# Second projections with K above 1024: the high weight tile streams both activation halves as one 512-column matmul

## Chip, cores and metric

One Trainium2 chip, one of its cores. The metric is the device time of one execution in microseconds (us). The kernel is built once and run on the core; times of the kernel before are from three runs.

## What is computed

Two blocks are applied to x of shape (1, 256, 1024), all in float32. The first block is a mixer (causal convolution, a Mamba-2 scan, gates) and a gated feed-forward; the second has two layers, each a linear-attention mixer and a squared-ReLU feed-forward. The change touches only the last projection of the three feed-forwards:

```python
def ffn_sublayer(h, w_ffn_in, w_ffn_down):
    gate, up = jnp.split(h @ w_ffn_in, 2, axis=-1)
    return (jax.nn.silu(gate) * up) @ w_ffn_down          # (256, 2816) @ (2816, 1024)
...
        x = x + gate * ffn_sublayer(h, w_ffn_in[i], w_ffn_down[i])
...
def _sq_relu_mlp(h, w1, w2):
    a = jax.nn.relu(jnp.matmul(h, w1))
    return jnp.matmul(a * a, w2)                          # (256, 4096) @ (4096, 1024)
...
        x = _layernorm(DEEPNORM_ALPHA * x + _sq_relu_mlp(x, mlp_w1[i], mlp_w2[i]).astype(x.dtype), ln2_g[i], ln2_b[i])
```

## The kernel before

**Precision.** Activations are kept transposed, features on the partitions and the 256 tokens (T) along the free axis. Each float32 operand of a projection is split into two float32r parts, a high and a low one: w = whi + wlo, h = hh + hl. A product is then whi·hh + whi·hl + wlo·hh, three matmuls of 256 columns for each 128x128 tile of weights.

**Weights.** All projections form one stream of blocks. A block holds up to 8 tiles along K and 256 output columns, that is two "tiles" h = 0 and 1 of 128 output columns. SyncE loads block after block into a ring of four `raw` buffers (L449). ScalarE writes `whi` (`split_hi`, L482), then VectorE (in some sections GpSimd) writes `wlo` (`split_lo`, L492). whi and wlo have four slots each, so the split of a tile starts when TensorE has finished the tile four before it (`w_used`).

**TensorE.** `pe_block` (L596 to L636) does a block: for each h it issues for every K tile the matmul with hh (L629) and the one with hl (L630), waits for wlo, and issues the k matmuls with wlo (L633). All of them add into `acc[:, q, 0:T]`. acc is four PSUM banks of 512 float32 each; q is the bank, and a section's tiles use only its first 256 columns (a few matmuls of other sections write 258).

**The three long sections.** `ffn_down` has K = 2816 in chunks of 6, 6, 5, 5 tiles, `mlp2_0` and `mlp2_1` have K = 4096 in chunks of 8, 8, 8, 8. Each has 16 blocks, four for each pair of output tiles, so a pair of banks fills over four blocks while the other pair is emptied. The activations are `HIDH` and `HIDL`, 32 tiles of 256 columns each, 32 KB apart in each partition.

**The residual.** `residual` (L2162 to L2173) is VectorE's evacuation: one operation for each of the 8 output tiles adds the bank to X (L2169 for the two mlp2, L2171 with the gate for ffn_down), and then counts up `acc_free`. Engines work their own instructions in order; they are joined by semaphores only.

**The end of a section.** The norm that follows is begun early. With three blocks to go ScalarE squares finished parts of X (L858, or L816 in the last section) and VectorE prepares `GLO` (L895) and sums (L914, L937). TensorE then sums X and its squares (L717, L718 for the first six parts; L750, L759, or L844 and L848 in the last section, for the last two) and starts the next section's first tile on unnormed activations (`pe_early`, L730, L737). The last two parts of X, k = 6 and 7, come out of the section's last block.

Of the kernel before, what the change touches and what calls it, by code (L numbers as in the profile page):

```python
# [15 lines left out]
F32R = mybir.dt.float32r  # L16
# [4 lines left out]
P = 128  # L21
# [55 lines left out]
class Section:  # L77


    def __init__(self, name, src, nb, kts=(KT,), lo="vector"):  # L80
        self.name, self.src, self.nb, self.kts = name, src, nb, list(kts)
        self.lo = lo
        self.flat = False
        self.chunks = len(self.kts)


def program(nc, a, out):
# [46 lines left out]
    for k in ("conv_b", "conv_a", "xbc", "z", "g", "conv_out", "ssm_out", "w_out", "ffn_in", "ffn_down", "a_qkv", "mlp1_0",  # L134
              "mlp2_0", "mlp1_1", "mlp2_1"):
        SEC[k].flat = True
    EARLY = {"ffn": "ffn_in", "final": "a_qkv", "ln1_0": "mlp1_0", "ln2_0": "b_qk", "ln1_1": "mlp1_1"}
    NORM_OF = {s: n for n, s in EARLY.items()}
    MIX_LOAD = {("xbc", 4): 16, ("xbc", 6): 17, ("z", 6): 18, ("z", 7): 19}
# [65 lines left out]
    with ExitStack() as ctx:  # L205
# [45 lines left out]
        def ar(name, tile, shape, dt=F32):  # L251
            return at(name, AR + tile, shape, dt)
# [36 lines left out]
            GLO[name] = (ar if lo_at else at)(f"GLO_{name}", lo_at or 72, [P, DT, WIDE], F32R)  # L289
        GHI["ln1_1"], GLO["ln1_1"] = GHI["ln1_0"], GLO["ln1_0"]  # L290
        XP = ar("XP", 26, [P, 3, T])
        HIDH = ar("HIDH", 0, [P, 32, T], F32R)
        HIDL = ar("HIDL", 32, [P, 32, T], F32R)
        TMP = ar("TMP", 64, [P, 4, T])
        TMQ = ar("TMQ", 68, [P, 4, T])

# [300 lines left out]
        def pe_block(pe, s, rhs, free=None, ready=None):  # L597

            def body(b, u, last, j, only=(0, 1)):
# [10 lines left out]
                for h in only:  # L610
                    if s.name in NORM_BEFORE and last and h == 1:
                        pe_parts(pe, NORM_BEFORE[s.name])
                    tt = 2 * b + s.t0 + h
                    pe.wait_ge(hi_ready, tt + 1)
                    if first:
                        if free:
                            free(b, u, h, j)
                        elif s.name == "g":
                            pe.wait_ge(acc_free, 2 * b + s.o0 + h + 3)
                        elif s.chunks == 1:  # L620
                            pe.wait_ge(acc_free, 2 * b + s.o0 + h + 1)
                        elif s.chunks == 2:
                            pe.wait_ge(acc_free, 4 * j + s.o0 + u // 2 * 2 + h + 1)
                        else:
                            pe.wait_ge(acc_free, 2 * j + s.o0 + h + (1 if s.flat else 3))
                    slot, q = (s.t0 + 2 * u + h) % 4, out_slot(s, u, h, j)
                    for i in range(k):
                        hh, hl = rhs(k0 + i)
                        pe.matmul(acc[:, q, 0:T], whi[:, slot, i], hh, start=first and i == 0, stop=False)  # L629
                        pe.matmul(acc[:, q, 0:T], whi[:, slot, i], hl, start=False, stop=False)  # L630
                    pe.wait_ge(raw_used, 2 * (b + s.w0) + h + 1)
                    for i in range(k):
                        m = pe.matmul(acc[:, q, 0:T], wlo[:, slot, i], rhs(k0 + i)[0], start=False,  # L633
                                      stop=final and i == k - 1)
                    m.then_inc(w_used, 1)
            return body  # L636

        def hrhs(k):
            return HH[:, k], HL[:, k]
# [1215 lines left out]
        def _(v):  # L1855
# [306 lines left out]
            def residual(s, scale):  # L2162

                def evac(b, u, h, j):
                    tile_done(v, s, b, h)
                    i = 2 * b + h if s.chunks == 1 else 2 * j + h
                    xt_, ot = X[:, ds(i, 1)], acc[:, out_slot(s, u, h, j), 0:T]
                    if scale is None:
                        v.tensor_tensor(xt_, xt_, ot, ALU.add).then_inc(acc_free, 1)  # L2169
                    else:  # L2170
                        v.scalar_tensor_tensor(xt_, ot, MOD[:, ds(i + scale, 1)], xt_, ALU.mult, ALU.add)\  # L2171
                         .then_inc(acc_free, 1)
# [876 lines left out]
```

## Time and profile before

| what | value |
|---|---|
| three runs | 1465.21, 1468.08, 1468.5 us, median 1468.08 |
| profiled execution, span from first to last instruction | 1462.3 us (no other time is recorded for it; the runs lie 2.9 to 6.2 us above the span) |
| TensorE matmul busy | 1386.1 us, 95% |
| VectorE busy | 1010.8 us, 69% |
| ScalarE busy | 775.5 us, 53% |
| GpSimd busy | 391.7 us, 27% |
| DMA | 223.86 MB, mean 153 GB/s |

Busy time is the time in which at least one instruction of the engine was under way. A matmul's duration in the trace holds its way through the array, so back-to-back matmuls overlap in it; what one costs is the distance between the starts of two neighbours. "PEclk" or the granted clock is the share of TensorE's full clock of 2.4 GHz; it has two levels here, 1.0 and 0.5 (1.2 GHz), and a value between is a mean over a stretch.

### The profile page before, as it was taken

The numbers are of one execution on the slowest core, as the hardware profiler recorded it, in microseconds if no ns is written. First come the engines' busy times: TensorE is split into PE (matmuls) and PEld (weight loads), VectorE is DVE, ScalarE is ACT, GpSimd is POOL, SyncE is SP. The second block draws the span as 40 slices with busy tenths as digits, with TensorE's granted clock in tenths as the row PEclk, the third lists the DMA queues.
The fourth block names the chain that finished last, engine by engine and source line by source line (L and its number), as shares of the span: only waits on it lengthen the run. The fifth ranks groups of instructions, "written<-read, shape, count | busy, mean of one in ns | idle before, by whom it ended". The sixth has DMA issues, their size and how long they took to land.

```text
span 1462.3 us, 27094 instructions
## 1 busy us (share of the span) xinstructions
PE 1386.1 (95%) x10999; PEld 1349.0 (92%) x10999; DVE 1010.8 (69%) x1790; ACT 775.5 (53%) x1221; POOL 391.7 (27%) x344
## 2 busy tenths in 40 slices
PE   4899999999999999999998899999999998999997
PEld 4899998989999999999988789999998997999996
DVE  5878899857587765679475568965466566986444
ACT  3534465577474443656763546654355744766343
POOL 1046784312510000038471401760007000320000
PEclk9899999999999999989999999999999999999998
DMA  9965663224556645745310004555554411465540
GB/s 352 378 210 178 190 213 116 87 94 163 177 202 231 218 150 162 221 116 173 101 44 1 1 30 145 173 179 197 176 170 124 138 58 59 148 199 184 191 144 29
DMA packets 202488, 223.86 MB, mean 153 GB/s; under 512 B 7608, under 2 KB 197723, under 8 KB 200317
## 3 DMA queue, kind: packets, MB, share of 16 engines
q1 hardware_dynamic: 201072, 220.67, 46.3%
q8 instruction: 87, 1.43, 0.4%
q10 hardware_dynamic: 1293, 1.47, 0.3%
q14 instruction: 36, 0.29, 0.1%
HBM read 221.07 MB, written 1.05 MB: 152 GB/s over the span
## 4 chain that ended last, share of the span: by engine, by line
PE 79%; DVE 10%; ACT 6%; issue 2%; POOL 1%; DMA 1%; SPq 0%; ACTq 0%; DVEq 0%; POOLq 0%
PE acc L629 19%; PE acc L630 19%; PE acc L633 19%; DVE pm L2011 2%; PE acc L730 1%; DVE wlo L492 1%; PE acc L576 1%; PE acc L577 1%; DMA XIN<-in_x 1%; ACT whi L482 1%; PE acc L583 1%; DVE ADA2B L1868 1%; PE acc L737 1%; PE acc L2826 1%; PE acc L2822 1%
## 5 line engine op out<-in xcount | busy, mean ns | idle before, releaser
L482 ACT ACTIVATE whi<-raw 128x1024 fp32r<-128x1024 f32 (+2 forms) x380 | 381.0, 1031 | 210.1 <-PE acc L633 197.3
L492 DVE TENSOR_TENSOR wlo<-raw,whi 128x1024 fp32r<-128x1024 f32 (+2 forms) x288 | 337.7, 1202 | 160.0 <-ACT whi L482 157.1
L492 POOL TENSOR_TENSOR wlo<-raw,whi 128x1024 fp32r<-128x1024 f32 x92 | 227.7, 2495 | 758.5 <-ACT whi L482 662.6
L629 PE MATMUL acc<-HH,whi 128*128 128x256 f32 x1664 | 414.9, 287 | 2.2 <-DVE XBC L2025 2.2
L630 PE MATMUL acc<-HL,whi 128*128 128x256 f32 x1664 | 411.2, 285 | 0.0
L629 PEld LDWEIGHTS acc<-HH,whi 128*128 128x128 f32 x1664 | 318.9, 192 | 6.1 <-issue 3.6
L630 PEld LDWEIGHTS acc<-HL,whi 128*128 128x128 f32 x1664 | 319.2, 192 | 0.3 <-issue 0.2
L633 PE MATMUL acc<-HH,wlo 128*128 128x256 f32 x1664 | 233.0, 283 | 0.3 <-POOL wlo L492 0.3
L633 PEld LDWEIGHTS acc<-HH,wlo 128*128 128x128 f32 x1664 | 213.8, 190 | 0.5 <-POOL wlo L492 0.5
L629 PE MATMUL acc<-HIDH,whi 128*128 128x256 f32 x688 | 170.0, 284 | 1.9 <-issue 1.0
L630 PE MATMUL acc<-HIDL,whi 128*128 128x256 f32 x688 | 169.2, 283 | 0.0
L629 PEld LDWEIGHTS acc<-HIDH,whi 128*128 128x128 f32 x688 | 132.0, 192 | 2.5 <-issue 2.4
L630 PEld LDWEIGHTS acc<-HIDL,whi 128*128 128x128 f32 x688 | 132.0, 192 | 0.1
L633 PE MATMUL acc<-HIDH,wlo 128*128 128x256 f32 x688 | 98.2, 283 | 0.0
L633 PEld LDWEIGHTS acc<-HIDH,wlo 128*128 128x128 f32 x688 | 89.5, 192 | 0.0
L2011 DVE SCALAR_TENSOR_TENSOR pm<-UP,par,pm 128x256 f32<-128x256 f32 x156 | 66.3, 479 | 0.0
L1344 POOL TENSOR_TENSOR AM<-ATT,gm 128x512 f32<-128x512 f32 x28 | 38.4, 1395 | 59.1 <-DVE ATT L2335 41.0
L1737 ACT ACTIVATE TMP<-acc 128x256 f32<-128x256 f32 x56 | 21.5, 384 | 58.8 <-PE acc L633 56.3
L2025 DVE SCALAR_TENSOR_TENSOR GB<-acc,par,GB 128x254 f32<-128x254 f32 (+1 forms) x96 | 45.2, 481 | 8.1 <-ACT GB L1595 5.6
L2414 DVE TENSOR_TENSOR TMQ<-TMP 128x256 f32<-128x256 f32 x64 | 29.4, 459 | 29.0 <-ACT HIDH L1740 28.9
L2025 DVE SCALAR_TENSOR_TENSOR XBC<-acc,par,XBC 128x255 f32<-128x255 f32 (+2 forms) x72 | 34.1, 477 | 10.6 <-ACT XBC L1434 10.0
L1700 ACT ACTIVATE M<-XYT 128x512 f32<-128x512 f32 x24 | 15.4, 640 | 39.2 <-DVE XYT L2360 33.8
(573 smaller groups left out, 2498.2 us busy)
## 6 DMA issues: line engine op xcount, KB each, us to landing
raw<-in_mlp_w SPq DMA_DIRECT2D x64, 1024.0 KB, 5.3
raw<-in_w_in SPq DMA_DIRECT2D x36, 1024.0 KB, 5.3
raw<-in_w_ffn_in SPq DMA_DIRECT2D x22, 1024.0 KB, 5.1
raw<-in_a_w_in SPq DMA_DIRECT2D x16, 1024.0 KB, 5.7
raw<-in_b_w_in SPq DMA_DIRECT2D x12, 1024.0 KB, 5.2
ADR<-in_w_ada_ffn SPq DMA_DIRECT2D x8, 1024.0 KB, 10.4
raw<-in_w_ssm_out SPq DMA_DIRECT2D x8, 1024.0 KB, 5.3
raw<-in_w_ffn_down SPq DMA_DIRECT2D x8, 768.0 KB, 4.8
```

The lines of the kernel that those rows point to most:

```text
L482: act.activation(whi[:, (s.t0 + 2 * u + h) % 4, 0:k], raw[:, place(s, b, u) % 4, 0:k, h * P:h * P + P], ACT.Copy).then_inc(hi_ready, 1)
L492: v.tensor_tensor(wlo[:, slot, 0:k], raw[:, place(s, b, u) % 4, 0:k, h * P:h * P + P], whi[:, slot, 0:k].bitcast(F32), ALU.subtract).then_ ...
L576: pe.matmul(acc[:, q, 0:T], whi[:, slot, i], rhs(i)[0], start=i == 0, stop=False)
L629: pe.matmul(acc[:, q, 0:T], whi[:, slot, i], hh, start=first and i == 0, stop=False)
L630: pe.matmul(acc[:, q, 0:T], whi[:, slot, i], hl, start=False, stop=False)
L633: m = pe.matmul(acc[:, q, 0:T], wlo[:, slot, i], rhs(k0 + i)[0], start=False, stop=final and i == k - 1)
L1344: pool.tensor_tensor(AM[u][:, lv % 2].rearrange("p (s c) -> p s c", s=4), ATT[u][:], mask, ALU.mult).then_inc(am_ok, 1)
L1700: act.activation(natural(M2[u], 1 << lv), alternate(XYT[u], 1 << lv), ACT.Copy).then_inc(m2_ok, 1)
L1737: act.activation(TMP[:, q], acc[:, out_slot(s, u, h), 0:T], ACT.Relu, bias=evac_bias(s, b, u, h))\
L2011: c.tick(v.scalar_tensor_tensor(ACC[:, i] if w_ == CW - 1 else sum_, src, wt, sums.get(i, sum_), ALU.mult, ALU.add))
L2025: ins = v.scalar_tensor_tensor(d_, x_, pc(w, i + 24 * tap), d_, ALU.mult, ALU.add)
L2414: c.link(v.tensor_tensor(TMQ[:, q], TMP[:, q], TMP[:, q], ALU.mult))
```

## The change

A section can be `wide`, and the three long ones are. The activations' two halves become one tensor HIDX, which lies where HIDH and HIDL lay. With the high weight tile one matmul streams 512 columns, 256 of the high half and 256 of the low one, and writes a whole bank: whi·hh into the first 256 columns, whi·hl into the second. The matmuls with wlo stay as they were and add into the first 256. The residual is then two operations for each output tile, the second waiting for the first (`c.link` counts up a semaphore and waits for it).

```diff
--- before.py
+++ after.py
@@ -81,6 +81,7 @@
         self.name, self.src, self.nb, self.kts = name, src, nb, list(kts)
         self.lo = lo
         self.flat = False
+        self.wide = False
         self.chunks = len(self.kts)
 
 
@@ -134,6 +135,8 @@
     for k in ("conv_b", "conv_a", "xbc", "z", "g", "conv_out", "ssm_out", "w_out", "ffn_in", "ffn_down", "a_qkv", "mlp1_0",
               "mlp2_0", "mlp1_1", "mlp2_1"):
         SEC[k].flat = True
+    for k in ('ffn_down', 'mlp2_0', 'mlp2_1'):
+        SEC[k].wide = True
     EARLY = {"ffn": "ffn_in", "final": "a_qkv", "ln1_0": "mlp1_0", "ln2_0": "b_qk", "ln1_1": "mlp1_1"}
     NORM_OF = {s: n for n, s in EARLY.items()}
     MIX_LOAD = {("xbc", 4): 16, ("xbc", 6): 17, ("z", 6): 18, ("z", 7): 19}
@@ -289,8 +292,8 @@
             GLO[name] = (ar if lo_at else at)(f"GLO_{name}", lo_at or 72, [P, DT, WIDE], F32R)
         GHI["ln1_1"], GLO["ln1_1"] = GHI["ln1_0"], GLO["ln1_0"]
         XP = ar("XP", 26, [P, 3, T])
-        HIDH = ar("HIDH", 0, [P, 32, T], F32R)
-        HIDL = ar("HIDL", 32, [P, 32, T], F32R)
+        HIDX = ar("HIDX", 0, [P, 2, 32, T], F32R)
+        HIDH, HIDL = HIDX[:, 0], HIDX[:, 1]
         TMP = ar("TMP", 64, [P, 4, T])
         TMQ = ar("TMQ", 68, [P, 4, T])
 
@@ -626,6 +629,10 @@
                     slot, q = (s.t0 + 2 * u + h) % 4, out_slot(s, u, h, j)
                     for i in range(k):
                         hh, hl = rhs(k0 + i)
+                        if s.wide:
+                            pe.matmul(acc[:, q].rearrange("p (a t) -> p a t", a=2), whi[:, slot, i], pair(s, k0 + i),
+                                      start=first and i == 0, stop=False)
+                            continue
                         pe.matmul(acc[:, q, 0:T], whi[:, slot, i], hh, start=first and i == 0, stop=False)
                         pe.matmul(acc[:, q, 0:T], whi[:, slot, i], hl, start=False, stop=False)
                     pe.wait_ge(raw_used, 2 * (b + s.w0) + h + 1)
@@ -634,6 +641,10 @@
                                       stop=final and i == k - 1)
                     m.then_inc(w_used, 1)
             return body
+
+        def pair(s, k):
+
+            return HIDX[:, :, k]
 
         def hrhs(k):
             return HH[:, k], HL[:, k]
@@ -2165,7 +2176,16 @@
                     tile_done(v, s, b, h)
                     i = 2 * b + h if s.chunks == 1 else 2 * j + h
                     xt_, ot = X[:, ds(i, 1)], acc[:, out_slot(s, u, h, j), 0:T]
-                    if scale is None:
+                    if s.wide:
+                        ol = acc[:, out_slot(s, u, h, j), T:2 * T]
+                        if scale is None:
+                            c.link(v.tensor_tensor(xt_, xt_, ot, ALU.add))
+                            v.tensor_tensor(xt_, xt_, ol, ALU.add).then_inc(acc_free, 1)
+                        else:
+                            c.link(v.scalar_tensor_tensor(xt_, ot, MOD[:, ds(i + scale, 1)], xt_, ALU.mult, ALU.add))
+                            v.scalar_tensor_tensor(xt_, ol, MOD[:, ds(i + scale, 1)], xt_, ALU.mult, ALU.add)\
+                             .then_inc(acc_free, 1)
+                    elif scale is None:
                         v.tensor_tensor(xt_, xt_, ot, ALU.add).then_inc(acc_free, 1)
                     else:
                         v.scalar_tensor_tensor(xt_, ot, MOD[:, ds(i + scale, 1)], xt_, ALU.mult, ALU.add)\
```

TensorE, the end of the last long section (`mlp2_1`): the last tile but one ends, the two sums of the first six parts follow, then the last tile and the sums of parts 6 and 7. Before (the pair L629, L630 stands eight times):

```order
L633 MATMUL acc<-HIDH,wlo 128x256 x8
L717 MATMUL pm<-NR,maskf 128x256
L718 MATMUL pm<-SQX,maskf 128x256
L629 MATMUL acc<-HIDH,whi 128x256
L630 MATMUL acc<-HIDL,whi 128x256
...
L633 MATMUL acc<-HIDH,wlo 128x256 x8
L844 MATMUL pm<-X,maskf 128x256 x2
L848 MATMUL pm<-SQX,maskf 128x256 x2
```

And with the change, at the same place:

```order
L640 MATMUL acc<-HIDX,wlo 128x256 x8
L728 MATMUL pm<-NR,maskf 128x256
L729 MATMUL pm<-SQX,maskf 128x256
L633 MATMUL acc<-HIDX,whi 128x512 x8
L640 MATMUL acc<-HIDX,wlo 128x256 x8
L855 MATMUL pm<-X,maskf 128x256 x2
L859 MATMUL pm<-SQX,maskf 128x256 x2
```

Sixteen matmuls of 256 columns became eight of 512; nothing else moved, and the lines are numbered 7 to 11 higher.

VectorE, the end of `ffn_down`: sums for the norm, the split of the next section's first two tiles, the residual of output part 6, GLO of part 6, the residual of part 7. Before:

```order
L895 SCALAR_TENSOR_TENSOR GLO_final<-X,par,GHI_final 128x256 x3
L914 TENSOR_TENSOR SQX<-SQX 128x768
L914 TENSOR_TENSOR SQX<-SQX 128x256
L937 TENSOR_TENSOR SQX<-SQX 128x256
L492 TENSOR_TENSOR wlo<-raw,whi 128x1024 x2
L2171 SCALAR_TENSOR_TENSOR X<-acc,MOD,X 128x256
L895 SCALAR_TENSOR_TENSOR GLO_final<-X,par,GHI_final 128x256
L2171 SCALAR_TENSOR_TENSOR X<-acc,MOD,X 128x256
L492 TENSOR_TENSOR wlo<-raw,whi 128x1024
```

With the change:

```order
L906 SCALAR_TENSOR_TENSOR GLO_final<-X,par,GHI_final 128x256 x3
L925 TENSOR_TENSOR SQX<-SQX 128x768
L925 TENSOR_TENSOR SQX<-SQX 128x256
L948 TENSOR_TENSOR SQX<-SQX 128x256
L495 TENSOR_TENSOR wlo<-raw,whi 128x1024 x2
L2185 SCALAR_TENSOR_TENSOR X<-acc,MOD,X 128x256
L2186 SCALAR_TENSOR_TENSOR X<-acc,MOD,X 128x256
L906 SCALAR_TENSOR_TENSOR GLO_final<-X,par,GHI_final 128x256
L2185 SCALAR_TENSOR_TENSOR X<-acc,MOD,X 128x256
L2186 SCALAR_TENSOR_TENSOR X<-acc,MOD,X 128x256
L495 TENSOR_TENSOR wlo<-raw,whi 128x1024
```

Each residual is two operations in the place of one, ahead of GLO and of the next split. The ends of the other two sections read alike, with L2182 and L2183 for L2169.

## Rows read from the trace of the kernel before

**Rows 1.** the page: busy time, share and instructions of each engine

```profile
PE 1386.1 (95%) x10999; PEld 1349.0 (92%) x10999; DVE 1010.8 (69%) x1790; ACT 775.5 (53%) x1221; POOL 391.7 (27%) x344
```

**Rows 2.** stretches of ffn_down, mlp2_0, mlp2_1: each engine's busy, PEclk, DMA share, GB/s

```profile
553.00:618.30 65.30, 65.19 (x542) 65.16 (x543) 36.95 (x53) 31.44 (x47) 0.00 (x0) 1.00 0.63 190
998.30:1091.40 93.10, 93.10 (x773) 93.00 (x774) 48.91 (x57) 41.52 (x52) 0.00 (x0) 1.00 0.58 189
1351.90:1445.00 93.10, 93.10 (x773) 93.00 (x774) 43.27 (x45) 35.36 (x39) 0.00 (x0) 1.00 0.40 134
```

**Rows 3.** the page: the matmuls with hh and high weights, xcount | busy us, mean ns

```profile
L629 PE MATMUL acc<-HIDH,whi 128*128 128x256 f32 x688 | 170.0, 284 | 1.9 <-issue 1.0
```

**Rows 4.** the chain of mlp2_1: start, us, what; first and last of 14 tiles

```profile
1402.99 0.96 PE acc L633 x8
...
1440.43 0.96 PE acc L633 x8
```

**Rows 5.** TensorE timeline at half clock: start, us, line; 256 columns each

```profile
41.63 0.41 PE L577 MATMUL acc<-HH,wlo 128*128 128x256 f32 x1
...
42.91 0.41 PE L577 MATMUL acc<-HH,wlo 128*128 128x256 f32 x1
```

**Rows 6.** TensorE timeline at full clock: float32r matmuls of 32 columns

```profile
65.86 0.26 PE L2587 MATMUL pm<-WSH,HL 128*128 128x32 f32 x1
...
66.98 0.26 PE L2585 MATMUL pm<-WSH,HH 128*128 128x32 f32 x1
```

**Rows 7.** weight loads: float32 matmuls, eight of 256 columns, then of 512

```profile
1446.82 1.70 PEld L688 LDWEIGHTS pm<-maskf 128*128 128x128 f32 x8
...
714.89 0.19 PEld L2748 LDWEIGHTS pm<-GM,maskf 128*128 128x128 f32 x1 [0.24 <-issue]
...
717.04 0.19 PEld L2748 LDWEIGHTS pm<-GM,maskf 128*128 128x128 f32 x1 [0.24 <-issue]
```

**Rows 8.** TensorE timeline: float32r whose 256 columns are two runs of 128

```profile
1151.98 0.28 PE L2940 MATMUL pm<-whi,HL 128*128 128x256 f32 x1
...
1156.49 0.28 PE L2939 MATMUL pm<-whi,HH 128*128 128x256 f32 x1
```

**Rows 9.** who waited, section mlp2_0: idle of ScalarE and VectorE ahead of a split

```profile
1038.87 1.06 ACT L482 ACTIVATE whi<-raw 128x1024 fp32r<-128x1024 f32 x1 [1.76 <-PE acc L633]
...
1040.03 1.23 DVE L492 TENSOR_TENSOR wlo<-raw,whi 128x1024 fp32r<-128x1024 f32 x1 [1.56 <-ACT whi L482]
```

**Rows 10.** VectorE timeline: a dependent pair in the tail

```profile
1446.38 0.42 DVE L1065 TENSOR_SCALAR NR<-pm 128x256 f32<-128x256 f32 x1 [0.79 <-PE pm L844]
1446.84 0.42 DVE L1066 SCALAR_TENSOR_TENSOR NR<-pm,NR 128x256 f32<-128x256 f32 x1
```

**Rows 11.** the chain around the end of ffn_down

```profile
609.53 0.75 ACT whi L482
...
610.37 0.82 DVE wlo L492
...
616.44 0.41 DVE X L2171
...
618.12 0.49 DVE X L2171
```

**Rows 12.** TensorE's wait at the end of ffn_down

```profile
619.11 0.70 PE L759 MATMUL pm<-SQX,maskf 128*128 128x256 f32 x2 [0.15 <-ACT SQX L858]
```

**Rows 13.** the end of mlp2_0: residual of part 7, and TensorE's later wait

```profile
1091.57 0.42 DVE L2169 TENSOR_TENSOR X<-X,acc 128x256 f32<-128x256 f32 x1 [1.39 <-PE acc L633]
...
1106.71 0.36 PE L576 MATMUL acc<-HH,whi 128*128 128x256 f32 x1 [1.95 <-ACT QK L1758]
```

**Rows 14.** the chain of the tail: residual of part 7

```profile
1445.16 0.43 DVE X L2169
```

**Rows 15.** two stretches: short matmuls, and behind the wait of 1.95 us

```profile
636.00:644.00 8.00, 8.00 (x52) 8.00 (x51) 7.00 (x16) 3.72 (x5) 3.48 (x2) 0.67 0.43 117
...
1107.00:1120.00 13.00, 13.00 (x112) 12.82 (x111) 7.39 (x15) 5.79 (x10) 10.88 (x26) 1.00 0.34 108
```

## Prediction

> **What bounds the kernel.** First the busy times: TensorE is busy for 95% of the span, the next engine for 69% [rows 1]. Then the three sections that the change touches, cut out as stretches: ffn_down 65 us, mlp2_0 and mlp2_1 93 us each; TensorE is busy for all of it at a granted clock of 1.00, which is the 2.4 GHz level [rows 2]. So TensorE sets their length, and the question is what one matmul costs it. A matmul's duration (283 ns) doesn't tell, as neighbours overlap; the distance of starts does. The chain of mlp2_1 names the first of a tile's eight wlo matmuls 14 times, 37.44 us from the first to the last [rows 4]: 13 tiles of 24 matmuls, 2.88 us a tile, **120.0 ns a matmul** of 256 columns. The stretches agree: 93.1 us less some 0.7 for two float32 sums is 92.4 us for 768 matmuls, 120.3 ns.
>
> **What is removed.** There are 688 matmuls with hh [rows 3], each with its partner with hl behind it (176 of each in ffn_down, 256 in each mlp2). A pair costs 2 x 120.0 = 240 ns. After the change there are 688 matmuls of 512 columns; the 688 with wlo stay.
>
> **What 512 float32r columns cost.** The trace has none, so from neighbours. At the half clock 256 columns follow each other at (42.91 - 41.63) / 6 = 213.3 ns [rows 5]: exactly one column a cycle at 1.2 GHz, and nothing for the weight load, which lies under the stream. At 2.4 GHz 256 columns are 106.7 ns of stream, but cost 120: 13.3 ns more. What keeps them is seen at 32 columns, where the stream is only 13 ns and yet the distance is (66.98 - 65.86) / 10 = 112 ns [rows 6]: that is the weight load, one for each matmul. At 256 columns load and stream are about equally long, and the load sticks out. A stream of 213 ns should cover it. The float32 matmuls show that it does: eight records of 256 columns (two cycles a column there, 213.3 ns of stream) have loads that take 1.70 us together, so (1.70 - 0.19) / 7 = 215.7 ns apart; those of 512 columns are (717.04 - 714.89) / 5 = 430 ns apart for 426.7 of stream, and the loads' own queue stands idle for 0.24 us ahead of each [rows 7]. So a stream of 213 ns costs 215.7 with its load. I take **215.7 ns for 512 columns**. Ends: 213.3 (the stream alone) below; 213.3 + 13.3 = 226.6 above, if the 13.3 is a fixed price of every float32r matmul; and 240 if it is a price of the columns (0.469 ns each).
>
> A reader may ask whether a moving operand in two runs, 32 KB apart, streams as fast. The nearest row is a float32r matmul whose 256 columns are two runs of 128 from two weight slots: 38 steps in 4.51 us, 118.7 ns [rows 8], as fast as one run.
>
> Gain of TensorE: 688 x (240.0 - 215.7) = **16.7 us**: 4.3 in ffn_down, 6.2 in each mlp2.
>
> The Trainium skill, "TensorE: Matmul & The Clock Gate", section "Back-to-back issue gap", puts the isolated gap at N / 2.4 + 2.5 ns. For a stream of 213 ns that is 215.8, as [rows 7] has it; for 256 columns it is 109.2, where [rows 4] show 120.0. By the page alone a pair would go from 218.4 to 215.8 ns and the change would give 688 x 2.6 = 1.8 us; the measured 120 speaks against it.
>
> **Whether the others follow.** A tile of mlp2 shrinks from 2.88 us to 8 x (215.7 + 120) = 2.69. ScalarE needs 1.06 us a tile and stood idle for 1.76 ahead of it, waiting for TensorE, not for data; VectorE needs 1.23 and stood idle for 1.56 [rows 9]. Splits run up to three tiles ahead. DMA is busy for 0.58 of the stretch at 189 GB/s [rows 2]; 7% more is 0.62. All hidden. PSUM: the other pair of banks is emptied over four blocks, over 20 us.
>
> **What is added: 24 more residual operations on VectorE.** A dependent pair starts 0.46 us apart for an operation of 0.42 [rows 10], so 0.04 us is the price of the link; a second residual costs 0.46 in mlp2 and 0.48 + 0.04 = 0.52 in ffn_down. For parts 0 to 5 VectorE's idle time and the splits' lead of over 5 us cover them. Parts 6 and 7 are another matter, where the next norm waits:
>
> - *End of ffn_down.* The chain leaves TensorE at 609.53 (ScalarE's split), is on VectorE without a gap from 610.37 to the residual of part 6 at 616.44, then of part 7 at 618.12 behind the GLO of part 6 [rows 11]; its square is what TensorE waits for at 619.11, so far for 0.15 us [rows 12]. VectorE's work here doesn't shrink, and both residuals grow: 2 x 0.52 = **1.04 us**. In the meantime TensorE has the hi matmuls of four tiles of 5, 20 x 24.3 = **0.49 us** of gain, with nothing to spend it on. TensorE's wait becomes 0.15 + 1.04 + 0.49 = 1.7 us, and 1.53 of the 4.3 us are lost. ScalarE's and VectorE's work of the norm follows the same chain, so nothing later takes it up.
> - *End of mlp2_0.* The residual of part 6 is early. That of part 7 starts 1.39 us after VectorE fell idle, on TensorE's tile; the norm's chain runs on from it, and TensorE waits for its end at 1106.71, for 1.95 us [rows 13]. One more operation: **0.46 us**.
> - *End of mlp2_1.* The residual of part 7 stands in the final chain itself [rows 14]: **0.46 us**.
>
> **Sum.** 16.7 - 1.04 - 0.49 - 0.46 - 0.46 = **14.3 us**. The profiled execution's span goes from 1462.3 to 1448.0 us. It has no other time of its own; the runs lie some 5.8 us above the span in the median, and I carry that over: 1468.1 - 14.3 = **1453.8 us**.
>
> **Rivals.**
>
> *A. A fixed price of 13.3 ns for each float32r matmul* (226.6 ns for 512 columns). For it: at full clock no float32r row is faster than stream + 12. Against: 32 columns would then be 27 ns, not 112. Gain 688 x 13.4 = 9.2, less 1.96 for residuals and 0.27 unused at ffn_down's end: 7.0, so 1461.1 us. Chance 0.08.
>
> *B. The 13.3 ns belong to the columns* (240 ns, no gain): the array can't fetch float32r columns faster than 0.469 ns each. For it: [rows 4] alone can't tell it from a load that sticks out. Against: the 112 ns at 32 columns is a load and nearly explains 120. Only the residuals remain: 1468.1 + 1.96 = 1470.0 us, within 0.2%. Chance 0.06. A neighbour of it: the pair really costs hardly more than one long matmul, narrow ones 109 ns each and not 120; then 1.8 us are gained and 1.96 lost, 1468.2 us. Against it speak [rows 4]: chance 0.01. (This is where the page of the Trainium skill named above would lead.)
>
> *C. Slower: the two runs 32 KB apart are fetched as two streams.* If the second run pays its own start, 512 columns are 2 x 120 plus a restart; with 13.3 ns for it, 253 ns: 688 x 13.3 + 1.96 = 11.1 us, 1479 us. It decides from (2.94 - 1.96) us / 688 = 1.4 ns above 240 on. Against it speak [rows 8], but their runs are 128 columns and the array was at 119 anyway. Chance 0.05.
>
> *D. Clock.* The waits of 1.7 and 2.4 us might bring the granted clock down. The 1.95 us wait of [rows 13] didn't: the 13 us behind it are at 1.00. The level falls where 32-column matmuls run, 0.67 over eight microseconds [rows 15]; such places only shift in time, and may gain or lose a few us of half clock, up to about 1.7 us either way. A fall in a long section itself would cost up to the double of its stretch; chance of a net slowdown from it 0.02.
>
> **How the numbers follow.** Forecast 0.78, A 0.08, B with its neighbour 0.07, C 0.05, D 0.02. About 0.2% (2.9 us) is what a measurement of this kernel tells from no change. Faster: forecast and A, 0.86; same: B, 0.07; slower: C and D, 0.07. The forecast's own range: 213.3 ns gives 18.4 - 2.5 = 15.9 us, and 1.7 more for the clock 1450.5; upwards 1457 with the clock against it and a load that sticks out by 2 ns. For 8 in 10 I take A in: **1450 to 1461.5 us**.
>
> **What would show it.** In the three sections one group of 688 matmuls with 512 columns, their starts 0.216 us apart, the wlo group still 0.120; a tile of mlp2 2.69 us; the sections shorter by 4, 6 and 6 us; loads 688 fewer, with gaps ahead of the hi ones. At the end of ffn_down a wait of TensorE for the square of about 1.7 us instead of 0.15; at the end of mlp2_0 one of about 2.4 instead of 1.95; in the tail two residuals 0.46 apart. 0.227 or 0.240 for the wide ones means A or B, more means C; a wait for a split inside a section would mean that an engine behind TensorE has become the bound, which I hold excluded by [rows 9].

## The result: 0.2% faster, a fifth of the forecast

| | before | changed |
|---|---|---|
| median of 20 runs, us | 1466.28 (1461.27 to 1468.69) | 1463.72 (1458.08 to 1466.06) |
| ratio | | 0.9979, 95% interval 0.997 to 0.9988 |
| span of the profiled execution, us | 1462.3 | 1460.5 |

The change gains 3.1 us by the ratio and its interval (1.8 to 4.4); the two medians stand 2.6 us apart. Forecast were 14.3 us and a time of 1453.8 us. The measured time lies above the range, and above rival A's 1461.1 us too.

**What the profile after shows.** First the page, busy time of each engine, the part that answers to [rows 1]:

```profile
PE 1382.3 (95%) x10311; PEld 1315.0 (90%) x10311; DVE 1021.5 (70%) x1814; ACT 775.6 (53%) x1221; POOL 391.5 (27%) x344
```

There are 688 matmuls and 688 loads fewer and 24 VectorE operations more, as the diff says, and yet TensorE is busy for only 3.8 us less. The page's costliest groups, for [rows 3] (out<-in, shape, xcount | busy us, mean ns of one | idle us just before them):

```profile
L633 PE MATMUL acc<-HIDX,whi 128*128 128x512 f32 x688 | 174.9, 394 | 1.9 <-issue 1.0
L633 PEld LDWEIGHTS acc<-HIDX,whi 128*128 128x128 f32 x688 | 123.3, 189 | 23.9 <-issue 2.4
L640 PEld LDWEIGHTS acc<-HIDX,wlo 128*128 128x128 f32 x688 | 95.2, 190 | 7.7
L640 PE MATMUL acc<-HIDX,wlo 128*128 128x256 f32 x688 | 97.5, 282 | 0.0
```

The loads' queue stood idle for 23.9 us ahead of the wide matmuls' loads, 35 ns each. That part of the forecast came true: the load no longer presses. The three sections as stretches, for [rows 2] (engine busy in the order PE, PEld, DVE, ACT, POOL, then PEclk, DMA share, GB/s):

```profile
554.70:618.20 63.50, 63.41 (x365) 55.79 (x366) 39.76 (x58) 31.25 (x47) 0.00 (x0) 1.00 0.65 194
999.30:1089.80 90.50, 90.42 (x517) 79.61 (x518) 51.67 (x64) 41.74 (x52) 0.00 (x0) 1.00 0.59 191
1352.50:1442.90 90.40, 90.38 (x517) 79.56 (x518) 46.20 (x52) 35.42 (x39) 0.00 (x0) 1.00 0.43 139
```

TensorE is still busy for all of it at a granted clock of 1.00 (2.4 GHz). Taken exactly, from the first start of a HID matmul to the last, the sections are 62.02, 90.21 and 90.21 us long, where they were 63.72, 92.95 and 92.95: shorter by 1.7, 2.7 and 2.7 us, **7.2 us** together, not by 4, 6 and 6. Why is in TensorE's timeline of `mlp2_1` (start, us, line, count; the starts are what counts):

```profile
1400.09 2.00 PE L633 MATMUL acc<-HIDX,whi 128*128 128x512 f32 x8
1401.93 1.11 PE L640 MATMUL acc<-HIDX,wlo 128*128 128x256 f32 x8
1402.88 2.00 PE L633 MATMUL acc<-HIDX,whi 128*128 128x512 f32 x8
1404.72 1.11 PE L640 MATMUL acc<-HIDX,wlo 128*128 128x256 f32 x8
```

Eight wide matmuls take 1401.93 - 1400.09 = 1.84 us, **230 ns each**, and a tile 2.79 us; forecast were 215.7 ns and 2.69 us. By their place in the tile, averaged over both mlp2, the eight are 233.3, 235.7, 228.5, 232.5, 230.8, 226.8, 226.9 and 226.8 ns apart (four of the 64 first ones, at 307 to 419 ns, have something else behind them and are left out): they settle at 226.8, which is the stream of 213.3 ns and 13.5. The wlo matmuls behind them begin at 113.4 and 119.1 and then stand at 120.0 as before.

The residuals. The chain at the end of `ffn_down`, for [rows 11], with TensorE's wait under it, for [rows 12]:

```profile
616.62 0.41 DVE X L2185
...
617.05 0.49 DVE X L2186
...
617.56 0.42 ACT SQX L869
...
618.42 0.49 DVE GLO_final L906
618.90 0.41 DVE X L2185
...
619.33 0.49 DVE X L2186
...
619.85 0.42 ACT SQX L869
```

```profile
620.32 0.70 PE L770 MATMUL pm<-SQX,maskf 128*128 128x256 f32 x2 [1.39 <-ACT SQX L869]
```

At the end of `mlp2_0` TensorE's later wait, for [rows 13], and in the tail the two residuals, for [rows 14]:

```profile
1105.35 0.36 PE L579 MATMUL acc<-HH,whi 128*128 128x256 f32 x1 [2.11 <-ACT QK L1769]
```

```profile
1443.05 0.42 DVE L2182 TENSOR_TENSOR X<-X,acc 128x256 f32<-128x256 f32 x1 [2.79 <-PE acc L640]
1443.51 0.42 DVE L2183 TENSOR_TENSOR X<-X,acc 128x256 f32<-128x256 f32 x1
```

The pairs are 0.43 us (with the gate) and 0.46 us apart, and the waits have grown from 0.15 to 1.39 and from 1.95 to 2.11 us. The account of the traces is then 7.2 - 1.24 - 0.16 - 0.46 = **5.3 us**, against 3.1 (1.8 to 4.4) in the runs.

### The profile page after: what moved, and what is told of

Same layout as the page of the kernel before. It is cut to its first block, busy times and chain, and to the rows that moved or that the text cites. A ratio compares the mean times of both kernels' runs of the same rounds, so it can differ in the third digit from the quotient of the medians.

```text
span 1460.5 us, 25742 instructions
## 1 busy us (share of the span) xinstructions
PE 1382.3 (95%) x10311; PEld 1315.0 (90%) x10311; DVE 1021.5 (70%) x1814; ACT 775.6 (53%) x1221; POOL 391.5 (27%) x344
## 4 chain that ended last, share of the span: by engine, by line
PE 79%; DVE 10%; ACT 6%; issue 2%; POOL 2%; DMA 1%; SPq 0%; ACTq 0%; DVEq 0%; POOLq 0%
PE acc L640 19%; PE acc L636 14%; PE acc L637 13%; PE acc L633 11%; DVE pm L2022 2%; PE acc L741 1%; DVE wlo L495 1%; PE acc L579 1%; PE acc L580 1%; DMA XIN<-in_x 1%; ACT whi L485 1%; PE acc L586 1%; DVE ADA2B L1879 1%; POOL AM L1355 1%; PE acc L748 1%
## 5 line engine op out<-in xcount | busy, mean ns | idle before, releaser
L633 PE MATMUL acc<-HIDX,whi 128*128 128x512 f32 x688 | 174.9, 394 | 1.9 <-issue 1.0
L633 PEld LDWEIGHTS acc<-HIDX,whi 128*128 128x128 f32 x688 | 123.3, 189 | 23.9 <-issue 2.4
L640 PEld LDWEIGHTS acc<-HIDX,wlo 128*128 128x128 f32 x688 | 95.2, 190 | 7.7
L640 PE MATMUL acc<-HIDX,wlo 128*128 128x256 f32 x688 | 97.5, 282 | 0.0
L1362 POOL TENSOR_SCALAR_AFFINE_SELECT W<-W 128x64 fp32r<-128x64 f32 x64 | 34.4, 538 | 4.4
L869 ACT ACTIVATE SQX<-X 128x256 f32<-128x256 f32 x40 | 16.4, 411 | 35.2 <-DVE X L2189 17.4
```

What stands on the lines that cost most here:

```text
L633: pe.matmul(acc[:, q].rearrange("p (a t) -> p a t", a=2), whi[:, slot, i], pair(s, k0 + i), start=first and i == 0, stop=False)
L1362: c.link(pool.affine_select(out=v, in_=v.bitcast(F32), compare_op=ALU.is_ge, fill=0.0, base=base_, pattern=pattern, channel_multiplier=cm))
```

## Experiments

The runs of before on the experiments' chips have medians of 1466.0 to 1466.9 us. Ratios are to those on the same chip. Diffs are against the changed kernel and are cut to the lines that matter (`...`); the operations with the gate are changed in the same way as those shown. "Section" is the time from the first to the last start of a HID matmul in a trace, for `ffn_down`, `mlp2_0` and `mlp2_1`. The theories: **fixed price** (some 13 ns on every float32r matmul at full clock, whatever its length), **load** (the 13 ns hang on the weight load), **two runs** (the second run of the moving operand costs the time), and for the lost remainder **residuals**.

### Are the two runs at fault?

The halves of the two mlp2 lie side by side, so a wide matmul reads 512 columns in one run; `ffn_down` stays as a control.

```diff
+        HIDY = ar("HIDY", 0, [P, 32, 2, T], F32R)
...
-            return HIDX[:, :, k]
+            return HIDX[:, :, k] if s.name == "ffn_down" else HIDY[:, k]
```

> The two mlp2 sections keep high and low half of a K tile side by side, so their 512 columns are one run; ffn_down keeps two runs 32 KB apart and is the control in the same kernel. Changed kernel: a steady 512-column matmul costs 226.8 ns, the first ones of a tile up to 235.7, mean 230.5, a tile of mlp2 2.79 us. Theory 1 (a fixed price of some 13.5 ns for each float32r matmul at full clock, which 512 columns pay once, plus a transient at a tile's start): nothing changes, 226.8 and 235.7 again, mlp2 90.2 us. Theory 2 (the second run is what costs): steady 215.7, a tile 2.69 us or less, mlp2 some 3 us shorter each, the kernel 6 us faster than the changed one; ffn_down unchanged.

Measured: 1462.76 us, ratio 0.998 (0.997 to 0.9991). TensorE's timeline:

```profile
1400.07 2.00 PE L634 MATMUL acc<-HIDY,whi 128*128 128x512 f32 x8
1401.91 1.12 PE L641 MATMUL acc<-HIDY,wlo 128*128 128x256 f32 x8
```

Again 1.84 us for eight, the same distances by place, settled at 226.8, and both mlp2 sections 90.21 us. The second run costs nothing here; rival C is excluded.

### What do the residuals cost alone?

Narrow matmuls again, but into two halves of the bank, with both residual operations:

```diff
-                            pe.matmul(acc[:, q].rearrange("p (a t) -> p a t", a=2), whi[:, slot, i], pair(s, k0 + i),
-                                      start=first and i == 0, stop=False)
+                            pe.matmul(acc[:, q, 0:T], whi[:, slot, i], hh, start=first and i == 0, stop=False)
+                            pe.matmul(acc[:, q, T:2 * T], whi[:, slot, i], hl, start=False, stop=False)
```

> The residual part alone: matmuls of 256 columns as before, the one with the low half writes the second half of the bank, and the residual is two operations. Matmuls as before (120 ns). If the residual's price is what I worked out (1.04 + 0.46 + 0.46 us, less what the longer cover takes back), this is 1.5 to 2.0 us slower than before, with a wait for the square of some 1.2 us at the end of ffn_down. Rival (the second operation costs more than that somewhere, which would explain that the changed kernel gained 3.1 us and not the 5 that 7.2 us of shorter sections less 2 would give): 3 to 4 us slower.

Measured: 1468.6 us, ratio 1.0021 (1.0005 to 1.0037), slower by 3.1 us (0.7 to 5.4), an interval that holds both the 1.5 to 2.0 us expected and the rival's 3 to 4. The sections are those of before, 63.72, 92.95 and 92.95 us. The waits of TensorE (what for: us in total, times, longest):

```profile
PE acc L579 <- ACT QK L1769: 2.1, 1, 2.1
PE pm L770 <- ACT SQX L869: 1.2, 1, 1.2
...
PE pm L855 <- DVE X L2183: 0.5, 1, 0.5
```

The residual half of the change is a loss by the runs, and its waits stand where forecast. 0.15 became 1.2, which is the 1.04 of two residuals without any gain of TensorE.

The other half alone: wide matmuls with one residual. The second half of the bank isn't added, so the result lacks whi·hl.

```diff
-                            c.link(v.tensor_tensor(xt_, xt_, ot, ALU.add))
-                            v.tensor_tensor(xt_, xt_, ol, ALU.add).then_inc(acc_free, 1)
+                            v.tensor_tensor(xt_, xt_, ot, ALU.add).then_inc(acc_free, 1)
...
```

> The wide matmuls alone: the second residual operation is left out, so the product of the high weights with the low activations is missing from the result. If the sections are 7.2 us shorter and nothing else is lost, this is 6.8 to 7.2 us faster than before and 1.6 to 2.0 us faster than the changed kernel; if about 2 us of the gain go astray elsewhere (a wait or the clock in the parts between), it is only some 5 us faster than before.

Measured: 1456.53 us, ratio 0.9943 (0.9924 to 0.9961), on six runs. As that gave more than the trace's 7.2 us, it was run again beside the changed kernel and a version that leaves the second residual out only for the last pair of output tiles of each section (there the result lacks whi·hl):

```diff
+                            if j == 3:
+                                v.tensor_tensor(xt_, xt_, ot, ALU.add).then_inc(acc_free, 1)
+                                return
...
```

> The changed kernel itself, on the same chip as the two below. By its trace the three sections are 7.2 us shorter and the longer residuals take back 1.2 + 0.2 + 0.4 us: 5.4 us faster than before; by its first 20 runs 3.1 us (1.8 to 4.4). It tells whether 3.1 stands.

> One residual operation everywhere, as before this run: 7.2 us faster than before by its trace (0.9951), 8.3 by its first runs (0.9943).

> All matmuls wide as in the changed kernel; the second residual operation is left out for the last pair of each section only (parts 6 and 7 lack the low activations), so 18 of 24 second operations stay. If the residual's price is at the sections' ends: as fast as the kernel with one residual everywhere, 1.8 us or more faster than the changed one (ratio to before 0.995). If it is spread over all 24 operations: a quarter of the distance between the two, some 1 us.

| on one chip, 12 runs each | median, us | ratio (95%) |
|---|---|---|
| changed kernel | 1462.37 | 0.9973 (0.9963 to 0.9983) |
| one residual everywhere | 1460.4 | 0.9958 (0.9945 to 0.997) |
| one residual in the last pair | 1459.71 | 0.9958 (0.9942 to 0.9974) |

The waits of the third:

```profile
PE acc L579 <- ACT QK L1769: 1.7, 1, 1.7
...
PE pm L770 <- ACT SQX L869: 0.3, 1, 0.3
```

One residual for all parts or only for the last two gives the same ratio. So the price of the second residual, 0.0015 or 2.2 us in the point values, fits the ends of the sections alone, where the traces put 1.86 us; the intervals overlap, so the runs by themselves don't prove it. The other 18 operations show no price, as forecast: the point values are equal, and the sections are 90.21 us long with them and without. Without them the gain is 6.2 us (4.4 to 8.1), which agrees with the trace's 7.2.

### Is it the weight load?

Half and a quarter of the weight columns (64 and 32 for 128), everything else the same. The output features of the columns left out aren't computed.

```diff
+                            pe.matmul(acc[0:64, q].rearrange("p (a t) -> p a t", a=2), whi[:, slot, i, 0:64],
+                                      pair(s, k0 + i), start=first and i == 0, stop=False)
...
+                            m = pe.matmul(acc[0:64, q, 0:T], wlo[:, slot, i, 0:64], rhs(k0 + i)[0], start=False,
+                                          stop=final and i == k - 1)
```

> In the three sections the weight tiles are 64 columns wide instead of 128, for hi and lo, so half of the output features are left out; loads are half as long. Theory 1 (fixed price per matmul): 512 columns 226.8 steady and 256 columns 120, as they were. Theory 3 (the load of the weights takes the price out of the stream, in proportion to its columns): 220 and 113. If 120 at 256 columns was a load that sticks out and 226.8 something else: 256 columns fall to 109 to 110, 512 stay.

> Weight tiles of 32 columns in the three sections, so only a quarter of the output features is computed. With 64 columns the 256-column matmul fell from 120 to 113 ns, the 512-column one stayed at 230. If the price of a short stream is in proportion to the weight load (13.3, 6.7, 3.3 ns): 110 for 256 columns. If half a load is already hidden and 113 is another floor: 113 again. For 512 columns: 216 to 220 if the load matters there at all, 227 to 230 if it is a fixed price of the long stream.

Measured: spans 1458.8 and 1459.0 us (one run each: 1460.64 and 1460.76). TensorE's timeline with 64 columns, then with 32:

```profile
1382.27 2.00 PE L633 MATMUL acc<-HIDX,whi 128*64 128x512 f32 x8
1384.12 1.08 PE L641 MATMUL acc<-HIDX,wlo 128*64 128x256 f32 x8
```

```profile
1382.24 2.01 PE L633 MATMUL acc<-HIDX,whi 128*32 128x512 f32 x8
1384.08 1.08 PE L641 MATMUL acc<-HIDX,wlo 128*32 128x256 f32 x8
```

The wide ones don't get cheaper, 1.85 and 1.84 us for eight, though they no longer settle: they lie between 224 and 236 ns at every place of the tile. The narrow ones fall from 120.0 to a settled 113.3 ns (some 115 in the mean), and no further with a quarter. A price in proportion to the load would have halved twice. The load theory falls for the wide matmuls; that the narrow ones give back half of their 13.3 ns with fewer weight columns stays unexplained.

### Is the price fixed?

Wide matmuls of 384 columns, 192 of each half. The last 64 tokens lack the products with the high weights.

```diff
+                            pe.matmul(acc[:, q, 0:384].rearrange("p (a t) -> p a t", a=2), whi[:, slot, i],
+                                      pair(s, k0 + i)[:, :, 0:192], start=first and i == 0, stop=False)
```

> The wide matmul streams two runs of 192 columns instead of 256, so 64 tokens of each half are left out of the high-weight products. Stream 160 ns at 2.4 GHz. Fixed price per matmul: 173.5 settled. A price of the columns, from 230.5 / 512: 173 too; from 226.8 / 512: 170. Load that only sticks out of short streams: 162. It measures whether the 13.5 ns are the same at a third length.

Measured: span 1428.3 us (one run 1430.1).

```profile
1381.62 1.55 PE L633 MATMUL acc<-HIDX,whi 128*128 128x384 f32 x8
1383.01 1.11 PE L640 MATMUL acc<-HIDX,wlo 128*128 128x256 f32 x8
```

1.39 us for eight, 174 ns; settled 173.3. The stream is 160.0. So with full loads the price on top is 13.3 ns at 256, 13.3 at 384 and 13.5 at 512 columns: it doesn't depend on the length. That is rival A. (It isn't the same for every weight load, as the half weights showed.)

The same step with half the weights and half the columns (256 as two runs of 128, and 128 for wlo; half of the features and half of the tokens left out):

```diff
+                            pe.matmul(acc[0:64, q, 0:T].rearrange("p (a t) -> p a t", a=2), whi[:, slot, i, 0:64],
+                                      pair(s, k0 + i)[:, :, 0:P], start=first and i == 0, stop=False)
```

> Weight tiles of 64 columns, and the streams halved: the wide matmul has 256 columns in two runs of 128 from the two halves, the wlo one has 128. If the fixed price depends on the columns streamed, 256 in two runs costs 113 like 256 in one run and 128 costs some 60 (53.3 + 6.7); if it is 13.3 whatever the shape, 120 and 67; if there is a floor from issue or load, 128 columns show it.

Measured: span 1367.4 us (one run 1369.16). The stretch of `mlp2_1`:

```profile
1297.00:1349.00 52.00, 47.82 (x507) 46.50 (x506) 44.34 (x52) 34.02 (x39) 0.00 (x0) 0.94 0.74 239
```

TensorE is idle for 4.2 of the 52 us and waits 2.3 us once, in `mlp2_0` 4.0 us, for ScalarE's split, and ScalarE in turn 7.4 us for weights: the bound has begun to move to the splits and the weights behind them. 256 columns take 113 to 119 ns and 128 some 58 to 62 (medians by place). This says little about the price. It does show that the 112 ns of [rows 6] are a floor of the full load, since 128 columns with half a load go below it. And it shows the room: both mlp2 sections shrank to 57.3 and 52.8 us before such waits took up more than a tenth of them.

### Is it float32r's?

The wide matmul reads the upper two bytes of each number as bf16, from the same places; the low bits are left out of that product.

```diff
+                            pe.matmul(acc[:, q].rearrange("p (a t) -> p a t", a=2), whi[:, slot, i].bitcast(bf)[:, 1::2],
+                                      pair(s, k0 + i).bitcast(bf)[:, :, 1::2], start=first and i == 0, stop=False)
```

> The wide matmul reads the upper two bytes of each element of weights and activations as bfloat16 (step of two elements), so the high-weight products lose precision; 512 columns, two runs, same places and loads. If the 13.5 ns belong to float32r (its loads of four bytes, or its stream): 215.7 ns, the tile 2.69 us. If they belong to any matmul with a load at full clock: 226.8 again.

Measured: span 1455.9 us (one run 1457.71).

```profile
1381.98 1.98 PE L634 MATMUL acc<-HIDX,whi 128*128 128x512 bf16 x8
1383.60 1.31 PE L641 MATMUL acc<-HIDX,wlo 128*128 128x256 f32 x8
1384.75 1.98 PE L634 MATMUL acc<-HIDX,whi 128*128 128x512 bf16 x8
```

Settled bf16 matmuls are 225.0 ns apart, 11.7 above the stream. (The record of the eighth reads early, so the tile is the safer measure: 1384.75 - 1381.98 = 2.77 us for 2.79.) The price is nearly the same for bf16, so it isn't float32r's alone.

### What does a change of length cost?

The wide matmuls start a tile at 233 to 236 ns and settle five places later. If each switch costs that, alternating wide and wlo for every K tile should cost more:

```diff
+                            if i == 0:
+                                pe.wait_ge(raw_used, 2 * (b + s.w0) + h + 1)
...
+                            m = pe.matmul(acc[:, q, 0:T], wlo[:, slot, i], hh, start=False, stop=final and i == k - 1)
...
```

> In the three sections the wide matmul of each K tile is followed at once by its wlo matmul, instead of eight wide ones and then eight narrow ones. In the changed kernel a wide matmul costs 226.8 ns when settled, but 235.7, 235.7, 228.5, 232.5, 230.8 in the first five places of a tile, and the first narrow one 113.4: a tile is 2.79 us. If the extra 29 ns a tile are a settling after each switch from short to long, the alternation is always in it: 235.7 + 113.4 = 349 ns a pair, 2.79 us a tile, no change to 0.5 us. If they are of the tile's start (the wait for semaphores and what ScalarE's split does then), only the first pairs show them: 226.8 + 119 = 346, 2.77 us a tile, 2 us faster in all. If the price of 13.5 is one of long streams behind each other, more than that.

Measured: 1465.39 us, ratio 0.9991 (0.9979 to 1.0004).

```profile
1400.07 0.40 PE L635 MATMUL acc<-HIDX,whi 128*128 128x512 f32 x1
1400.30 0.28 PE L637 MATMUL acc<-HIDX,wlo 128*128 128x256 f32 x1
...
1401.13 0.40 PE L635 MATMUL acc<-HIDX,whi 128*128 128x512 f32 x1
```

Three pairs take 1401.13 - 1400.07 = 1.06 us, 353 ns a pair, where settled ones would take 226.8 + 120.0 = 346.8. The mlp2 sections are 91.22 us, 1.0 longer than the changed kernel's; `ffn_down`, with chunks of 5 and 6, is 0.6 shorter (61.41). Switching at every step costs some 6 ns a pair.

### A version that leaves the last parts narrow

Keep the wide matmuls, but let the parts whose residual stands at a section's end add into one half, as before: part 7 in all three sections, and part 6 in `ffn_down`.

```diff
-                        if s.wide:
+                        if spread(s, j, h):
...
+            return s.wide and not (j == 3 and (h == 1 or s.name == "ffn_down"))
```

> Wide matmuls for all output parts but those whose residual stands in a norm's chain: part 7 in all three sections and part 6 in ffn_down are done by narrow matmuls into one half, with one residual operation. The sections gain 2.38 + 2.38 + 1.27 = 6.0 us against before, and the waits for the square (0.15 to 0.3 us), for QK (1.95) and the tail (17.4 us) are as before: 5.7 to 6.0 us faster than before (ratio 0.996), some 0.7 us faster than the changed kernel by its trace, up to 2.8 by the runs. Rival (the residual's price is not at the ends but spread over all 24): no faster than the changed kernel.

> The same kernel as in the run before with mixed parts, on the same chip as its variant in blocks: ratio to before 0.996 again, 5 to 6 us faster.

Measured: 1460.97 us, ratio 0.9962 (0.9948 to 0.9975), and on another chip 1458.75 us, 0.9951 (0.9938 to 0.9964). The sections are 62.5, 90.54 and 90.54 us, and the waits:

```profile
PE acc L579 <- ACT QK L1773: 1.7, 1, 1.7
...
PE pm L774 <- ACT SQX L873: 0.2, 1, 0.2
```

It gives up 1.1 us of the sections' 7.2 and saves the 1.9 us at their ends: 5.6 and 7.2 us faster than before, with the whole result computed. Against the changed kernel these two terms put it only 0.8 us ahead. The runs' ratios are lower than the changed kernel's 0.9979 and 0.9973, but the intervals overlap (0.997 to 0.9988 and 0.9963 to 0.9983 there), so that it beats the changed kernel is likely and not shown.

On top of it, the order within a block: both tiles' wide matmuls (16), then both tiles' wlo (16), which halves the switches:

```diff
+                    if s.wide and not last:
+                        if h == 0:
+                            continue
+                        for h_ in range(2):
...
```

> e11's kernel (wide but for the output parts whose residual is exposed), and in every block but a section's last the wide matmuls of both tiles come first, 16 in a row, then the 16 with wlo: half as many switches between long and short. If the extra 29 ns ahead of the settled 226.8 (less 8 at the first narrow ones) are paid once for each switch, a block of mlp2 falls from 5.59 to 5.57 us, 45 blocks, 0.9 us faster than e11 (ratio to before 0.9955). If they are a thing of the tile's semaphore wait, nothing. Rival: TensorE gives the weight slots back later and waits for a split: slower than e11.

Measured: 1460.83 us, ratio 0.9959 (0.9943 to 0.9974).

```profile
1403.46 3.82 PE L633 MATMUL acc<-HIDX,whi 128*128 128x512 f32 x16
1407.12 1.11 PE L645 MATMUL acc<-HIDX,wlo 128*128 128x256 f32 x8
```

16 take 3.66 us, 228.8 ns each for 230: after the first five places all stand at 226.7. The settling is paid once a switch, and halving the switches shortens a section by 0.24 us (90.30 for 90.54), which the runs don't see.

## Why the prediction was wrong

**What bounds the kernel**: right. TensorE sets the three sections before and after, one matmul's price decides, and 120.0 ns for 256 columns held.

**What is removed**: right in number (688 pairs) and in the 240 ns of a pair.

**What 512 float32r columns cost**: this is the step that failed. I took 215.7 ns, from float32 matmuls with the same stream, on the argument that at 256 columns the load sticks out and a longer stream would cover it. Measured are 230.5 in the mean and 226.8 settled; the step failed in its cost and in its reason. The gain of 16.7 us became 688 x (240 - 230.5) = 6.5 us, and 0.7 from the first wlo matmuls of each tile: 7.2. The 384 columns showed that the excess over the stream doesn't depend on the length, 13.3 to 13.5 ns from 256 to 512 columns, and the half and quarter weights that a shorter load doesn't lower it at 512. A load that sticks out of a short stream and is covered by a longer one would do neither. (At 256 columns half of the 13.3 ns did go with a shorter load, which stays unexplained.) Rival A had this size, 226.6 ns, with a chance of 0.08. What I held against it, that 32 columns should then take 27 ns and not 112, is no argument: a load of 112 ns can be one floor and a stream plus 13 another, and at 32 columns the first one rules. A's own sum, 7.0 us, still lacked the settling: 230.5 - 226.6 = 3.9 ns a matmul, 2.7 us.

The trace of before could have told. It has float32 matmuls of 128 columns, at two cycles a column a stream of 106.7 ns, just that of 256 float32r columns, and with the same load. TensorE's timeline before, in the scan:

```profile
762.34 1.06 PE L2826 MATMUL acc<-M,PS 128*128 128x128 f32 x8
763.23 1.06 PE L2822 MATMUL pm<-PS,M 128*128 128x128 f32 x8
```

Eight of them in 0.89 us are 111 ns each (by their single starts 111.7). If the load made 106.7 ns into 120, it would do so here as well; 111.7 is just the floor of 112 that 32 columns show. Equal stream, equal load (190 to 196 ns in the mean for a load's record in either case), and 8 ns apart. All the rows fit a price that only streams of one column a cycle pay, and only at the full clock: the float32 rows of [rows 7] have +2.4 and +3.3 ns, the half clock of [rows 5] has +0. I had used both as if they spoke of the load. That the rate of the columns is what brings the price is read from these rows, and no experiment varied it alone. The Trainium skill, "TensorE: Matmul & The Clock Gate", section "Back-to-back issue gap", gives N / 2.4 + 2.5 ns as the gap of a single matmul, not of a stream of load and matmul pairs; worked out for 512 columns that is an estimate of 215.8 ns. The trace doesn't agree with it for a stream: the settled 226.8 here is 11 above it, as 120.0 was 10.8 above its 109.2.

**The two runs**: right, shown by the version with one run.

**Whether the others follow**: right. TensorE has no idle time between the first and the last HID matmul of a section, DMA at 0.59 and 191 GB/s; a tile shrank by only 0.09 us, though.

**End of ffn_down**: right in mechanism, and a little less than forecast since the gain was. 0.15 + 1.04 + 20 x 9.5 ns = 1.38 us; measured 1.39, forecast 1.7. **End of mlp2_0**: the wait grew by 0.16 and not by 0.46, to 2.11 and not 2.4. **End of mlp2_1**: the pair is 0.46 apart, as forecast; the whole tail behind the last HID matmul grew from 17.41 to 17.73 us. With one residual only, the waits are 0.3 and 1.7, and without the wide matmuls 1.2 and 2.1, so they are the residuals'.

**The sum**: 5.3 us by the traces, 3.1 (1.8 to 4.4) and, on another chip, 4.0 (2.5 to 5.4) by the runs. The forecast missed one wait, in the attention some 130 us behind `mlp2_0`. TensorE's timeline, before and after:

```profile
1219.70 0.68 PE L2968 MATMUL pm<-KQ 128*128 128x128 f32 x4 [1.62 <-DVE SS L2489]
```

```profile
1220.37 0.68 PE L2988 MATMUL pm<-KQ 128*128 128x128 f32 x4 [1.99 <-DVE SS L2509]
```

It is 1.97 to 2.00 us in the traces with both residuals at the sections' ends and 1.62 or 1.63 in those without; why, no run shows. That is 0.37 us, and leaves 4.9.

**The base** was off too. 5.8 us was taken as the distance of a run's time from its span, but the three runs and the profiled execution are different executions. Each run that has both on record lies 1.8 to 3.4 us above its own span, 1.9 in the median, so the profiled execution of before took some 1464 us, about 2 less than the median. One place where executions differ: in the scan TensorE waits once for VectorE (L2648), 0.3 us in the traces of before and after and 4.2 us in 12 of the 17 traces.

**Clock (rival D)**: within the span TensorE's half clock sums to 69.2 us in the trace before and 62.7 after, yet single places moved in both directions. Behind `mlp2_0`, before and after:

```profile
1091.40:1160.00 68.60, 65.62 (x506) 62.32 (x504) 41.33 (x69) 43.67 (x70) 25.63 (x44) 0.98 0.40 127
```

```profile
1089.80:1160.00 70.20, 67.45 (x505) 63.54 (x503) 41.78 (x70) 43.33 (x69) 25.43 (x44) 0.95 0.40 129
```

The granted clock is 0.98 before and 0.95 after: one stretch of 3.4 us at half clock became one of 6.8. From the last HID matmul of `mlp2_0` to the first of `mlp2_1` it took 260.64 us and then 262.93. Of these 2.29 us the second stretch of half clock explains up to 1.7, and the two longer waits 0.16 and 0.37. The first HID matmul of all comes at 553.1 in the one and 554.8 in the other, where the kernels don't differ yet, and at 553 to 559 in all the profiles. Such places move a single profile by more than the effect. The many runs tell more: the mean granted clock is 0.9772 over 44 runs with all wide matmuls and both residuals, and 0.9780 over 83 runs of before on the experiments' chips. The difference of 0.0008 (0.0002 to 0.0013) would cost at most 0.0008 x 1461 = 1.2 us, an estimate from these figures. With the 0.37 this could take up most of what is missing between 5.3 us and the runs' 3.1 and 4.0; why the granted clock is lower stays open.

**Rival B** (240 ns) is excluded by the 230. In short: the step that failed was the 215.7 ns for 512 columns, a price taken from rows of another kind, chosen because one of two readings made them fit, with the other reading at 0.08.

## What to carry to other kernels

Before a wider matmul is credited with hiding its weight load, look in the trace for two kinds of matmul with the same stream time and the same load: if they differ, the excess isn't the load's. Joining two 256-column matmuls saved one price of some 13 ns at full clock here, less what the change of length costs: 9.5 ns a pair, and no more. Operations moved from a matmul's accumulation to VectorE showed no price in the middle of a section and cost 0.16 to 0.52 us each where a norm waits: it is worth trying to leave the last parts as they were.

## What was unexpected of the hardware

Distances between settled back-to-back matmuls at 2.4 GHz, each with its own load of 128 weight columns unless said:

| columns, type | stream, ns | distance, ns | above |
|---|---|---|---|
| 256 float32r | 106.7 | 120.0 | 13.3 |
| 384 float32r | 160.0 | 173.3 | 13.3 |
| 512 float32r | 213.3 | 226.8 | 13.5 |
| 512 bf16 | 213.3 | 225.0 | 11.7 |
| 256 float32r, 64 or 32 weight columns | 106.7 | 113.3 | 6.6 |
| 128 float32 (two cycles a column; at the load's floor of 112) | 106.7 | 111.7 | 5.0 |
| 256 float32 | 213.3 | 215.7 | 2.4 |

At the half clock the excess of 256 float32r columns is gone, 213.3 ns [rows 5]. A change of length costs too: the first five wide matmuls of a tile are together 27 ns above five settled ones, of which the first two wlo matmuls give 7.5 ns back. What in the array the 13 ns are, and why fewer weight columns lower the price of 256 columns and not that of 512, no run here shows.
